# Expert gate and up products in three float32r halves, with three weight buffers read during the output stage

### What is the reference?

```python
h = x + merged @ w_o
out = h + hier_moe(rmsnorm(h, norm2_w), w_router_group, b_router_group,
                   w_router_expert, b_router_expert, w_gate, w_up, w_down)

def hier_moe(x, ...):
    ...                     # top group of 4, then the top 2 of its 4 experts, weights in combine
    h = silu(einsum('btd,edf->btef', x, w_gate)) * einsum('btd,edf->btef', x, w_up)
    return einsum('btef,efd->btd', h * combine[..., None], w_down)
# D_MODEL 1024, EXPERT_FF 256, 16 experts, all float32
```

### Which lines change?

The gate and up weights and the transposed rows are split into a float32r part that is rounded and a float32r rest; each float32 product becomes three float32r products (high by high, high by rest, rest by high), while the down products stay plain float32. There are three weight buffers instead of four, each with the rounded half beside it (the rest takes the place of the raw weights). The first three experts are asked for during the output stage, whose h tile becomes double-buffered. ScalarE and GpSimd split experts 0 and 1 in the route stage; VectorE splits all others in the expert stage and does nothing else there. ScalarE takes over the copies out of PSUM, and GpSimd makes the rest of the rows and the product of silu and up.

```diff
-BUFFERS = 4
+BUFFERS = 3
+EXPERT = KC * 512 + 2 * D
+AT_WH = WORDS - 2 * BUFFERS * EXPERT
+AT_WX = WORDS - BUFFERS * EXPERT
...
 # phase_output
-        H = sb("h", NT, D)
+        x, hn, H, ... = sb("x", 2, D), sb("hn", 2, D), sb("h", 2, D), ...
...
                     sp.dma_start(K["hn_dram"][cols(j), :], hn[:ROWS[j], j % 2, :]).then_inc(hn_out[j % 2], 16)
+                if i % 2 and i // 2 < BUFFERS:
+                    load_expert(sp, A, K, i // 2, i // 2)
...
+                    if i >= 2:
+                        dve.wait_ge(scaled, i - 1)
+                        dve.wait_ge(h_out[i % 2], 16 * (i // 2))
...
 # phase_route
-            for e in range(BUFFERS):
-                load_expert(sp, A, K, e, e)
...
+            def round_gates(e):
+                rows = slice(KC * e, KC * e + KC)
+                act.activation(K["GUh"][:, rows, :], K["GU"][:, rows, :], ACT.Copy).then_inc(w_rounded, 1)
+            act.wait_ge(K["w_in"][0], 48)
             act.wait_ge(exp_in, 1)
...
+            round_gates(0)
+            act.wait_ge(K["w_in"][1], 48)
+            round_gates(1)
+        @block.gpsimd
+        def _(pool):
+            for e in range(2):
+                rows = slice(KC * e, KC * e + KC)
+                pool.wait_ge(w_rounded, e + 1)
+                pool.tensor_tensor(K["GUl"][:, rows, :], K["GU"][:, rows, :], K["GUh"][:, rows, :].bitcast(F32), ALU.subtract)
...
 # phase_experts
+            for e in range(BUFFERS, E):
                 ends = sp.value_load(K["ends"][0:1, e - BUFFERS:e - BUFFERS + 1], min_val=0, max_val=SLOTS)
+                if e > BUFFERS + 1:
+                    sp.wait_ge(weights_ready, e - BUFFERS + 1)
                 sp.wait_ge(y_made, ends + 1)
                 load_expert(sp, A, K, e, e % BUFFERS)
+        @block.vector
+        def _(dve):
+            for e in range(2, E):
+                b = e % BUFFERS
+                dve.wait_ge(K["w_in"][b], 48 * (e // BUFFERS + 1))
+                for low, raw, high, rows in (... the two halves of the expert's KC rows ...):
+                    dve.tensor_copy(K[high][:, rows, :], K[raw][:, rows, :])
+                    dve.drain()
+                    ins = dve.tensor_tensor(K[low][:, rows, :], K[raw][:, rows, :], K[high][:, rows, :].bitcast(F32), ALU.subtract)
+                ins.then_inc(weights_ready, 1)
...
+            def rest_of_rows(j, par):        # GpSimd
+                pool.wait_ge(x_placed, j + 1)
+                high, low, raw = XT[par]
+                pool.tensor_tensor(low, raw, high.bitcast(F32), ALU.subtract).then_inc(x_split, 1)
+            def hidden(j, par):
+                pool.wait_ge(activated, j + 1)
+                pool.tensor_tensor(hg[par], hg[par], up[par], ALU.mult).then_inc(h_done, 1)
...
+            def tile(j, ahead=True):
+                hidden(j, j % 2)
+                if ahead:
+                    pool.wait_ge(turned, j + 2)
+                    gather(j + 3, (j + 1) % 2)
+                if j:
+                    store(j - 1)
+                rest_of_rows(j + 2, j % 2)
...
+                pe.wait_ge(x_split, j + 1)   # TensorE, step of tile j
                 pe.wait_ge(weights_ready, e + 1)
                 for k in range(KC):
-                    mm = pe.matmul(psum[:, 2 + par, :], XT[par][:, k, :], K["GU"][:, bass.ds(KC * b + k, 1), :], start=(k == 0), stop=(k == KC - 1))
+                    rows = bass.ds(KC * b + k, 1)
+                    pe.matmul(psum[:, 2 + par, :], high[:, k, :], K["GUh"][:, rows, :], start=(k == 0), stop=False)
+                    pe.matmul(psum[:, 2 + par, :], high[:, k, :], K["GUl"][:, rows, :], start=False, stop=False)
+                    mm = pe.matmul(psum[:, 2 + par, :], low[:, k, :], K["GUh"][:, rows, :], start=False, stop=(k == KC - 1))
                 mm.then_inc(gu_done, 1)
-                if not end:
-                    turn(i + par, 1 - par)
                 if before is not None:
                     down(j - 1, 1 - par, first, before)
+                if not end:
+                    turn(i + 1, par)
                 turn_hidden(j, par)
...
+            def place(j, par, first=False):  # ScalarE
+                high, _, raw = XT[par]
+                act.wait_ge(turned, j + 1)
+                ...
+                act.activation(high..., psum[:, 0:2, :]..., ACT.Copy)
+                act.activation(raw..., psum[:, 0:2, :]..., ACT.Copy).then_inc(x_placed, 1)
```

More of the change, by code:

```diff
@@ L208, in build @@
         phase_merge(nc, A, K, out, sb, psum)
-        sb.free((SMALL, AT_PAIR), (AT_PAIR + 6 * D, WORDS))
+        K["GU"], K["Wd"] = sb.at(AT_WX, "GU", BUFFERS * KC, 512), sb.at(AT_WX + BUFFERS * KC * 512, "Wd", BUFFERS * 2, D)
+        K["w_in"] = [sem(f"expert_w_in{b}") for b in range(BUFFERS)]
+        sb.free((SMALL, AT_PAIR), (AT_PAIR + 6 * D, AT_WX))
         phase_output(nc, A, K, out, sb, psum)
[L212 to L217, removed]
+        K["into"], K["share"], K["last_into"] = K["knorm"][:, 0:SLOTS].bitcast(I32), K["combine"][:, 0:SLOTS], K["combine"][:, SLOTS:SLOTS + 4].bitcast(I32)
+        K["GUl"] = sb.at(AT_WX, "GU_lo", BUFFERS * KC, 512, dt=F32R)
+        K["GUh"] = sb.at(AT_WH, "GU_hi", BUFFERS * KC, 512, dt=F32R)
+        sb.free((SMALL, AT_WH))
         phase_route(nc, A, K, sb, psum)
-        sb.free((SMALL, start))
+        sb.free((SMALL, AT_WH))
         phase_experts(nc, A, K, out, sb, psum)
@@ L1910, in phase_output @@
             sem(n) for n in ("h_made", "h_done", "ssq_done", "rstd_done", "scaled", "hn_done", "turned", "t_done", "routed", "r_done"))
-        hn_out, h_out = [sem("hn_out0"), sem("hn_out1")], sem("h_out")
+        hn_out, h_out = [sem("hn_out0"), sem("hn_out1")], [sem("h_out0"), sem("h_out1")]
         Wo, wl, ssq, rstd = K["Wo"], K["Wol"], sb("ssq", NT), sb("rstd", NT)
@@ L1916, in phase_output @@
         mh, ml = [sb("m_hi", KC, P, dt=F32R) for _ in range(2)], K["ml"]
-        H = sb("h", NT, D)
-        x, hn, hs, w2, wr, hT, junk = sb("x", 2, D), sb("hn", 2, D), sb("hs", D), sb("w2", D), sb("wr", KC, P), sb("hT", KC, P), sb("junk", D)
+        x, hn, H, hs, w2, wr, hT, junk = sb("x", 2, D), sb("hn", 2, D), sb("h", 2, D), sb("hs", D), sb("w2", D), sb("wr", KC, P), sb("hT", KC, P), sb("junk", D)
         block = st.enter_context(nc.Block())
@@ L1941, in _ @@
                         load_merged(sp, K, i + 1)
-                    sp.dma_start(out["y_all"][cols(j), :], H[:ROWS[j], j, :]).then_inc(h_out, 16)
+                    sp.dma_start(out["y_all"][cols(j), :], H[:ROWS[j], j % 2, :]).then_inc(h_out[j % 2], 16)
                     sp.wait_ge(hn_done, j + 1)
                     sp.dma_start(K["hn_dram"][cols(j), :], hn[:ROWS[j], j % 2, :]).then_inc(hn_out[j % 2], 16)
+                if i % 2 and i // 2 < BUFFERS:
+                    load_expert(sp, A, K, i // 2, i // 2)
             j = NT - 1
             sp.wait_ge(h_done, j + 1)
-            sp.dma_start(out["y_all"][cols(j), :], H[:ROWS[j], j, :]).then_inc(h_out, 16)
+            sp.dma_start(out["y_all"][cols(j), :], H[:ROWS[j], j % 2, :]).then_inc(h_out[j % 2], 16)
             sp.wait_ge(hn_done, j + 1)
@@ L1951, in _ @@
                 sp.wait_ge(hn_out[q], 16 * (5 - q))
-            sp.wait_ge(h_out, 16 * NT)
+                sp.wait_ge(h_out[q], 16 * (5 - q))
         @block.tensor
@@ L2004, in norm @@
                 act.drain()
-                act.activation(junk[:r], H[:r, i, :], ACT.Square, accum_out=ssq[:r, i:i + 1]).then_inc(ssq_done, 1)
+                act.activation(junk[:r], H[:r, i % 2, :], ACT.Square, accum_out=ssq[:r, i:i + 1]).then_inc(ssq_done, 1)
                 act.wait_ge(rstd_done, i + 1)
@@ L2008, in norm @@
                     act.wait_ge(hn_done, i)
-                act.activation(hs[:r], H[:r, i, :], ACT.Copy, scale=rstd[:r, i:i + 1]).then_inc(scaled, 1)
+                act.activation(hs[:r], H[:r, i % 2, :], ACT.Copy, scale=rstd[:r, i:i + 1]).then_inc(scaled, 1)
             def place(i):
@@ L2065, in _ @@
                     dve.wait_ge(x_in[i % 2], 32 if i == 0 else 16 * (i // 2 + (2 if i % 2 == 0 else 1)))
-                    dve.tensor_tensor(H[:r, i, :], psum[:r, 2 * (i % 2):2 * (i % 2) + 2, :].rearrange("p a b -> p (a b)"),
+                    if i >= 2:
+                        dve.wait_ge(scaled, i - 1)
+                        dve.wait_ge(h_out[i % 2], 16 * (i // 2))
+                    dve.tensor_tensor(H[:r, i % 2, :], psum[:r, 2 * (i % 2):2 * (i % 2) + 2, :].rearrange("p a b -> p (a b)"),
                                       x[:r, i % 2, :], ALU.add).then_inc(h_done, 1)
@@ L2092, in phase_route @@
             "c_in", "exp_in", "exp_out", "counted", "prefixed", "placed", "table_made"))
+        w_rounded = sem("w_rounded")
         bias, consts, strict, ones, tok, valid, emask = sb("bias", 20), sb("consts", 53), sb("strict", P), sb("ones", P), sb("tok", NT), sb("valid", NT), sb("emask", E, NT)
@@ L2296, in phase_experts @@
```

(163 more changed lines are left out.)

### What did one profiled run look like?

The page is one execution under the profiler, slowest core; times in us unless marked ns, Lnnn a source line. Parts: engine busy times, 40 slices in busy tenths (PEclk is TensorE's granted clock), DMA queues, the critical chain, the costliest instruction groups (busy, mean ns, idle before and its releaser), DMA issues. The chain is left out here.

```text
span 1719.1 us, 26280 instructions
## 1 busy us (share of the span) xinstructions
PE 1485.2 (86%) x9351; PEld 1115.3 (65%) x9352; DVE 676.6 (39%) x1536; ACT 513.4 (30%) x1206; POOL 292.8 (17%) x509
## 2 busy tenths in 40 slices
PE   5999899976888888866777999999799459999996
PEld 3555555555878787764557999999577334444442
DVE  4544665574655555453313221212422332112211
ACT  2433343343655555542223111110322101011100
POOL 1000110112333333322320000000000001222121
PEclk8999999987899999987888999999899769999998
DMA  7002200031010201207945222112344566979863
GB/s 234 1 1 66 92 28 14 23 93 50 7 56 9 67 9 53 86 29 248 332 122 180 67 59 83 55 51 87 118 144 140 191 227 202 295 232 274 236 177 49
DMA packets 155618, 192.73 MB, mean 112 GB/s; under 512 B 13608, under 2 KB 125743, under 8 KB 155503
## 3 DMA queue, kind: packets, MB, share of 16 engines
q1 hardware_dynamic: 142894, 147.16, 26.4%
q0 software_dynamic: 12608, 44.05, 9.6%
HBM read 152.18 MB, written 39.79 MB: 112 GB/s over the span
## 5 line engine op out<-in xcount | busy, mean ns | idle before, releaser
L2409 PE MATMUL psum<-GU,XT 128*128 x416 | 185.6, 599 | 5.8 <-issue 4.2
L2409 PEld LDWEIGHTS psum<-GU,XT 128*128 128x128 f32 x416 | 77.7, 192 | 95.2 <-issue 94.8
L1804 PE MATMUL psum<-x_hi,Wg_hi 128*128 128x368 f32 x384 | 127.8, 333 | 9.2 <-DVE Wg_lo L1864 9.2
L1805 PE MATMUL psum<-x_lo,Wg_hi 128*128 128x368 f32 x384 | 127.9, 333 | 0.0
L1806 PE MATMUL psum<-x_hi,Wg_lo 128*128 128x368 f32 x384 | 127.3, 332 | 0.0
L536 PE MATMUL psum<-xT,Wr 128*128 128x368 f32 x384 | 124.4, 478 | 3.0 <-PEq L241 3.0
L541 PE MATMUL psum<-Wr,xT 128*128 128x512 f32 (+1 forms) x288 | 126.6, 592 | 0.0
L1061 PE MATMUL psum<-Wa_hi,x_hi 128*128 128x384 f32 (+1 forms) x288 | 105.3, 365 | 20.2 <-DVE Wa_lo L1309 9.8
L1888 DVE TENSOR_TENSOR g<-g,psum 128x368 f32<-128x368 f32 x48 | 23.6, 534 | 205.4 <-PE psum L1818 205.4
L536 PEld LDWEIGHTS psum<-xT,Wr 128*128 128x128 f32 x384 | 72.8, 193 | 48.2 <-issue 8.4
L1062 PE MATMUL psum<-Wa_lo,x_hi 128*128 128x384 f32 (+1 forms) x288 | 101.7, 353 | 0.0
(11 more groups left out here) (365 smaller groups left out, 3064.7 us busy)
## 6 DMA issues: line engine op xcount, KB each, us to landing
Kp<-cache_k SPq DMA_DIRECT2D x64, 256.0 KB, 5.0
Vp<-cache_v POOLq DMA_DIRECT2D x64, 256.0 KB, 4.9
GU<-w_gate SPq DMA_DIRECT2D x16, 1024.0 KB, 5.7
GU<-w_up SPq DMA_DIRECT2D x16, 1024.0 KB, 12.7
Wd<-w_down SPq DMA_DIRECT2D x16, 1024.0 KB, 13.7
Wr<-w_in SPq DMA_DIRECT2D x8, 1024.0 KB, 7.6
Wg<-w_in SPq DMA_DIRECT2D x16, 512.0 KB, 5.2
Wa<-w_in SPq DMA_DIRECT2D x12, 512.0 KB, 5.5
```

The costliest lines, as they stand in the source:

```text
L1804: pe.matmul(banks[j], wh[:, k, half(j)], xh[:, k, chunk(n)], start=(k == 0), stop=False)
L1805: pe.matmul(banks[j], wh[:, k, half(j)], xl[:, k, chunk(n)], start=False, stop=False)
L2409: mm = pe.matmul(psum[:, 2 + par, :], XT[par][:, k, :], K["GU"][:, bass.ds(KC * b + k, 1), :], start=(k == 0), stop=(k == KC - 1))
```

### How fast was the old version?

| what | value |
|---|---|
| median of 3 runs | 1722.9 us (1717.65 to 1727.18) |
| profiled execution, its own time | 1720.72 us |
| span of the profile | 1719.1 us |
| mean granted TensorE clock | 0.939 |
| busy: PE, DVE, ACT, POOL | 86%, 39%, 30%, 17% of the span |
| costliest line: gate and up products, L2409 | 185.6 us busy in 416 records |
| down products, L2396 | 93.7 us busy in 208 records |

### What did the forecast say?

The prediction took TensorE to bound the expert stage. From 1723 us it took 40 for cheaper products and added 25 for weight waits and 2 for output-stage loads, about 1710; it forecast 1708 us, range 1684 to 1732.

### What happened to the run time?

The edit cost 3.5% of the run time.

The changed kernel takes 1782.93 us (median of 4 runs, 1779.26 to 1787.54) against 1723.18 us before: a ratio of 1.035, with a 95% interval of 1.0313 to 1.0388. The forecast was 1708 us with a range up to 1732, so it was wrong in size and in direction.

What follows compares the result with a forecast made beforehand.

Steps and rivals of the forecast that it cites:

- The gain of the products: Expert stage: float32r products at 0.22 us each cut a tile from 11.39 to about 9.8 us, giving back 40 us.
- Weights read in the output stage: Output stage: weights read there may hold up that stage's loads by 2 us.
- The waits for weights: Expert stage: TensorE waits for weights to land (13.7 us) and be split (8 to 10 us), 25 us in all.
- the prediction's way to slower: Expert stage: competition stretches reads and splits to 30 us per expert, waits 55 us, about 1740 us; slower overall given 0.16.
- The start of the expert stage: Two ScalarE copies, a GpSimd subtraction and a longer end add about 4 us; an earlier first gather saves about 4.

### Why was the prediction wrong?

The main cause, stated outright: the cheaper products gave back about 31 us, but feeding them cost about 94 us: 20 us in the output stage, 16 us in the route stage and 58 us in the expert stage, less about 1 us at the ends. So the kernel took 1782.9 us instead of 1723.2, where 1708 was forecast. The error of 75 us is made up of some 9 us too much gain, 18 us in the output stage (put at 2), 16 us in the route stage (put at nothing) and 33 us in the expert stage (put at 25). The larger failure was not in reading TensorE but in pricing what the new work does to engines and queues beside it.

- **The gain of the products**, put at 40 us from 0.22 us a product: right in mechanism, too large, in part by a slip in the scaling. The 0.167 us read for 368 columns scale to 0.232 us for 512, and with that the same sum gives 35 us. A float32r product of 512 columns started 0.233 us after the last, and the step fell from 11.39 to 10.15 us, 31 us over 25 steps.
- **Weights read in the output stage, put at 2 us**: the first of the steps that failed. The stage grew from 105.8 to 126.2 us. The request for the next tile's merged rows goes out behind 3 MB of weights in the same queue, and the next tile cannot be rounded until those rows have landed. With the reads moved back behind the output stage, and ScalarE's wait for them moved along, the stage fell to 107.4 us and the kernel from 1782.9 to 1763.9 us. The forecast saw that loads would be held up, and gave it 2 us without a row; three reads cost 20 us, some 7 us each. Whether the order in the queue or the load on the DMA engines holds the rows up stays open.
- **Nothing was charged for the split in the route stage.** GpSimd's two subtractions of 4,096 elements (8.9 us each) held two of VectorE's small operations for 8.5 us each, on the chain that makes the tiles' list. With those subtractions moved to VectorE, at the start of the expert stage, the two fell to 0.19 us, the route stage by 13.0 of its 16.4 us and the kernel to 1768.2 us. When the subtractions ran at another moment, other small operations, of 9 and 18 columns, took 8.4 and 8.7 us. The Trainium skill, "SBUF — State Buffer", section "Who interferes with whom", says that VectorE and GpSimd share a pair of SBUF ports, that a VectorE operation with two SBUF inputs or in a two-port mode and a GpSimd operation that reads SBUF keep each other out for the whole length of the one that came first, and "Issue order, not op shape, decides who blocks." The trace agrees: operations of 0.2 us lasted 8.4 to 8.7 us while GpSimd subtracted.
- **The waits for weights**, put at 25 us from 13.7 us of landing and 8 to 10 us of splitting: the mechanism was right, the term too small, and expert 3's wait was 13.05 us for a forecast of 12. The 13.7 us are the landing of the last of an expert's three loads, from its own request; from the first request to the start of the split it was 14.6 to 17.6 us. The split took 7.1 us undisturbed and 8.4 us on average. All waits that the profile puts down to the split came to 32.9 us, and 12.9 us of waits ahead of the same products have no releaser in the profile. With the reads moved back and the route stage's subtractions moved to VectorE the kernel took 1744.3 us, and a fourth buffer then took off 21 us.
- **What the split does beside those waits** was left out of the sum, though the prediction's way to slower named competition with GpSimd's work. GpSimd's product of 256 columns took up to 2.84 us while VectorE subtracted and 0.72 us without. With four buffers, leaving out the later splits took the kernel from 1723.6 to 1699.5 us, with the reads still running, so the split is the cause of that loss. By which link it reaches TensorE stays open. TensorE's idle time ahead of the gate and up products fell by 15.7 us with it: 6.2 us of waits for split weights and 9.3 us of waits for which the profile names no releaser. That GpSimd's lengthened operations carry the latter isn't shown, and one wait of 1.90 us speaks against it: GpSimd's work for that tile had been done 5.5 us before the wait began, and TensorE went on as VectorE's split of another expert ended.
- **The granted clock** wasn't priced. After its waits of 13.05, 3.2, 4.5 and 7.8 us TensorE went on at 1.2 GHz at first (granted clock 0.50), products 0.43 us apart instead of 0.233; over these four steps this is about 10 us, and 3 us more over the second step of the stage, which ran so behind a wait of 1.72 us. This is worked out as the part of their excess over 10.15 us that isn't idle time ahead of the products.
- **The start of the expert stage** went as forecast in sum, its terms not measured apart: two ScalarE copies and a subtraction more against a gather that no longer queues behind weights. From the route stage's last VectorE operation to the first product it was 14.0 us before and 13.4 us after.

The prediction's rival for slower gave 1740 us, by reads and splits of 30 us an expert and 55 us of waits, all in the expert stage. Expert 3 took about 24 us, the waits put down to the split were 32.9 us, and the kernel took 43 us longer than the rival's figure. That it took 1744.3 us once the reads and the route stage's subtractions were moved comes near that figure by luck, since other losses make up the difference.

### What carries over to other kernels?

When a change moves work to engines that are idle by the page, ask of each such operation what else runs in its window and not only how long it takes: here a long GpSimd operation on SBUF stopped VectorE's short ones, and VectorE's split stopped GpSimd's, gathers included. When a read is moved ahead "for free", look at what the same queue must carry next and when that is needed. And a stage that gets faster needs its buffers counted again: the time from request to use grew here by the split, while a buffer was taken away.

### What did the runs show of the hardware that was not expected?

- A VectorE cast of nine columns lasted 8.43 us beside a GpSimd subtraction and 0.17 us without it; in the other direction GpSimd's product of 256 columns went from 0.72 to 2.84 us beside a VectorE subtraction.
- GpSimd's gathers, which only issue a transfer, took 1.89 us on average while VectorE split weights and 1.21 us when it didn't. The Trainium skill, "SBUF — State Buffer", section "SBUF: two separate sides", tells that descriptors of transfers issued by GpSimd are made on its own cores and can't be written while VectorE runs a two-port copy; these numbers agree. A subtraction, which is no copy, held gathers as well: two of 2.86 us ended 0.86 us after a VectorE subtraction did.
- VectorE's cast of 2,048 elements from SBUF to float32r took 1.23 us, about twice the rate of its copy out of PSUM (1.22 us for 1,024), so the undisturbed split was 7.1 us; beside GpSimd's work it was 8.4 us on average.
